# Expert choice kept as slots, two more expert groups computed early, and near expert weights copied on chip

### Which function is being tuned?

```python
s = jnp.einsum('thpd,pkd->thpk', q, sub_keys)
top_s, top_i = lax.top_k(s, PEER_TOPK)                     # 16 of 128, two sides
cand = top_s[:, :, 0, :, None] + top_s[:, :, 1, None, :]   # 16 x 16 sums
cand_idx = top_i[:, :, 0, :, None] * PEER_KEYS + top_i[:, :, 1, None, :]
best_s, best_pos = lax.top_k(cand.reshape(t, PEER_HEADS, -1), PEER_TOPK)
idx = jnp.take_along_axis(cand_idx.reshape(t, PEER_HEADS, -1), best_pos, axis=-1)
wts = jax.nn.softmax(best_s, axis=-1).astype(hx.dtype)
act = jax.nn.gelu(jnp.einsum('td,thkd->thk', hx, u[idx]), approximate=False)
return jnp.einsum('thk,thkd->td', wts * act, v[idx])
```

### What does the change do?

- The choice keeps the 16 chosen candidates of a head as slots: each one's value, its position among the 256 sums (from which come its two keys), and its weight. The 256 sums are made on GpSimd. The exponential runs over 16 slots in place of 256 candidates.
- A token's expert weights are now one product in place of two: a one-hot tile of the second keys against a tile that holds a slot's weight at its first key. The tiles lie in three buffers in place of four.
- The u products of groups 4 and 5 are done early too, in full float: 16 of their 128 products behind the early groups, 102 between the expert weights' products, 10 behind them. Their split u phases go, and so does the split of the modulated activations (`hp_split`) ahead of them.
- The weights of groups 0 and 1 are copied from the tile on chip; groups from 2 on are stored and loaded as before. The first rows of v are loaded earlier and into other places, and the first two pieces of group 0 are split during the weights' stage.

The diff, cut to its core (declarations and places of tiles are left out):

```diff
             for r in range(DC // LANES):
...
+                do.wait("dve", "less")
+                do("exp", nc.scalar.activation(slot_exp[:, r * LANES:(r + 1) * LANES, :], slot_exp[:, r * LANES:(r + 1) * LANES, :], ACT.Exp))
                 do.end()
...
-            for g in range(EARLY):
+            for g in range(IN_X):
...
-            pe.wait_ge(early_kept, EARLY)
+            pe.wait_ge(early_kept, IN_X - 1)
+            for n in range(DC):
+                late_product(pe, n)
             barrier(pe, "scores", "cand")
             do = Do(pe, st_mt, "pe")
...
+            for q in range(2):
                 for t in range(NT):
+                    last = nc.tensor.transpose(bank(0, q * T + t * P, P), slots_of(slot_row[q], t), ident)
+            do("rows", last)
+            for t in range(NT):
+                last = nc.tensor.transpose(bank(1, t * P, P), slots_of(slot_weight, t), ident)
+            do("weights", last)
+            do.end()
+
+        def late_product(pe, n):
+
+            g, r, c = IN_X + n // (GROUP * DC), n // DC % GROUP, n % DC
+            if c == 0:
+                pe.wait_ge(u_landed[r], g * 16 + 16)
+            if n == GROUP * DC:
+                S["mix"].upto(pe, "act", "weights", 0)
+            last = nc.tensor.matmul(bank(10 - 2 * g + r // 2, (r % 2) * T, T), ring[:, r, c * P:(c + 1) * P], hp[:, c, :], start=(c == 0), stop=(c == DC - 1))
+            if c == DC - 1:
+                last.then_inc(early_made, 1)
+
+        def choose_pool(pool):
+            for r in range(DC // LANES):
+                do = Do(pool, st_cand, "pool", r)
+                S["top"].upto(pool, "dve", "indices", 2 * r + 1)
+                if r:
+                    do.wait("dve", f"i0_{LANES - 1}", r - 1)
+                for l in range(LANES):
+                    head = r * LANES + l
+                    do(f"sum{l}", nc.gpsimd.tensor_tensor(
+                        cand[:, l, :].rearrange("p (a b) -> p a b", b=TOPK), topv[:, 2 * head, :][:, :, None].to_broadcast([P, TOPK, TOPK]),
+                        topv[:, 2 * head + 1, :][:, None, :].to_broadcast([P, TOPK, TOPK]), ALU.add))
+                do.end()
...
             for r in range(DC // LANES):
                 do = Do(dve, st_cand, "dve", r)
                 head = [r * LANES + l for l in each_lane]
+                do.wait("pool", f"sum{LANES - 1}")
                 for l in each_lane:
+                    do(f"m0_{l}", nc.vector.max(slot_value[:, head[l], 0:8], cand[:, l, :]))
                 do.own()
                 for l in each_lane:
+                    do(f"r0_{l}", nc.vector.match_replace(crest[:, l, :], slot_value[:, head[l], 0:8], cand[:, l, :], -BIG))
                 for l in each_lane:
+                    do(f"i0_{l}", nc.vector.max_index(slot_at[:, head[l], 0:8], slot_value[:, head[l], 0:8], cand[:, l, :]))
+                do.own()
                 for l in each_lane:
+                    do(f"m1_{l}", nc.vector.max(slot_value[:, head[l], 8:16], crest[:, l, :]))
                 do.own()
                 for l in each_lane:
+                    do(f"i1_{l}", nc.vector.max_index(slot_at[:, head[l], 8:16], slot_value[:, head[l], 8:16], crest[:, l, :]))
+                these = slice(r * LANES, (r + 1) * LANES)
+                do("less", nc.vector.tensor_tensor(slot_exp[:, these, :], slot_value[:, these, :], slot_value[:, these, 0:1].to_broadcast([P, LANES, TOPK]), ALU.subtract))
+                do.own()
+                do("bits0", nc.vector.tensor_scalar(side_bits[0][:, these, :], slot_at[:, these, :], 4, None, ALU.logical_shift_right))
+                do("bits1", nc.vector.tensor_scalar(side_bits[1][:, these, :], slot_at[:, these, :], TOPK - 1, None, ALU.bitwise_and))
+                do.own()
+                for q in range(2):
+                    do(f"side{q}", nc.vector.tensor_copy(side[q][:, these, :], side_bits[q][:, these, :]))
+                do.own()
+                for q in range(2):
+                    do(f"same{q}", nc.vector.tensor_tensor(picks[q], sides_of(r, q), iota[:, 0:TOPK][:, None, :].to_broadcast([P, LANES * TOPK, TOPK]), ALU.is_equal))
+                do.own()
+                for q in range(2):
+                    do(f"pick{q}", nc.vector.tensor_tensor(picks_of(q), picks_of(q), keys_of(r, q), ALU.mult))
+                do.own()
+                for q in range(2):
+                    do(f"row{q}", nc.vector.tensor_reduce(slot_row[q][:, these, :], picks[q], AX_X, ALU.add))
+                do.wait("act", "exp")
+                do("total", nc.vector.tensor_reduce(slot_sum[:, these, 0], slot_exp[:, these, :], AX_X, ALU.add))
...
         def expw_dve(dve):
+            S["mix"].upto(dve, "act", "weights", 0)
+            for r in range(NR):
+                if r >= NHOT:
+
+                    dve.wait_ge(weights_made, r - (NHOT - 1))
+                for n in range(NB4):
+                    t = r * NB4 + n
+                    nc.vector.tensor_scalar(hot_weight[r % NHOT][:, n, :], iota, by_slot[:, 0, t:t + 1], weight_by_slot[:, t:t + 1], ALU.is_equal, ALU.mult)
+                nc.vector.tensor_tensor(hot_key[r % NHOT], iota[:, None, :].to_broadcast([P, NB4, P]),
+                                        by_slot[:, 1, r * NB4:(r + 1) * NB4].rearrange("p (t o) -> p t o", o=1).to_broadcast([P, NB4, P]), ALU.is_equal).then_inc(hot_made, 1)
+                if r in AHEAD_REST:
+                    remainder(dve, AHEAD_REST[r], AHEAD_REST[r], v_source(0, AHEAD_REST[r]))
 
         def expw_pe(pe):
+            for r in range(NR):
+                pe.wait_ge(hot_made, r + 1)
+                if r >= 4:
+                    pe.wait_ge(weights_kept, r - 3)
+                for n in range(NB4):
+                    last = nc.tensor.matmul(bank(4 + r % 4, n * P, P), hot_key[r % NHOT][:, n, :], hot_weight[r % NHOT][:, n, :], start=True, stop=True)
+                last.then_inc(weights_made, 1)
+                for n in range(LATE[0] + (LATE[1] - LATE[0]) * r // NR, LATE[0] + (LATE[1] - LATE[0]) * (r + 1) // NR):
+                    late_product(pe, n)
+            for n in range(LATE[1], 2 * GROUP * DC):
+                late_product(pe, n)
 
         def expw_act(act):
+            for r in range(NR):
+                q, first = divmod(r * NB4, 64)
+                if q >= 2 and first == 0:
 
                     act.wait_ge(w_stored[q % 2], 16)
+                act.wait_ge(weights_made, r + 1)
+                nc.scalar.activation(ewf[q % 2].rearrange("p (i t) -> p t i", t=64)[:, first:first + NB4, :],
+                                     bank(4 + r % 4).rearrange("p (t i) -> p t i", i=P), ACT.Copy).then_inc(weights_kept, 1)
+                if r % 16 == 15:
+
+                    act.wait_ge(weights_kept, r + 1)
+                    nc.scalar.activation(ring[:, 0:2, D + T * q:D + T * q + T], ewf[q % 2][:, 0:2 * T].rearrange("p (k n) -> p k n", n=T), ACT.Copy).then_inc(near_kept, 1)
...
         def experts_pe(pe):
-            u_pe(pe, EARLY, 0)
             residual_pe = Do(pe, st_res, "pe")
...
         def weigh(dve, g, k):
 
-            dve.wait_ge(wexp_landed[k], (g // 2) * 16 + 16)
+            if g < 2:
+                dve.wait_ge(near_kept, 4)
+            else:
+                dve.wait_ge(wexp_landed[k], (g // 2) * 16)
...
+            for s in range(GROUP):
+                after_early_row(IN_X, s)
+                load_u_row(IN_X + 1, s)
+                if s == 1:
+                    store_w(0)
+            store_w(1)
+            for s in range(3):
+                after_early_row(IN_X + 1, s)
+                load_v_row(0, s)
+                if s == 1:
+                    store_w(2)
+            sp.wait_ge(w_stored[0], 32)
+            load_v_row(0, 3)
+            load_v_row(1, 2)
+            store_w(3)
+            after_early_row(IN_X + 1, 3)
+            for s in (0, 1, 3):
+                load_v_row(1, s)
+            sp.wait_ge(w_stored[1], 32)
+            sp.wait_ge(w_tail_stored, 16)
+            load_w(2, 0)
+            for s in range(3):
+                load_v_row(2, s)
+            load_w(3, 1)
+            sp.wait_ge(gact_split, 2)
+            load_v_row(2, 3)
+            for s in range(GROUP):
+                products_used(0 if s < 3 else 1, s)
+                load_v_row(3, s)
+            load_w(4, 0)
```

More of the change, by code:

```diff
@@ L698, in build @@
         st_top = stage("top", 2 * DC // LANES, dve=lanes("m0_", "rest", "i0_", "m1_", "i1_") + "indices")
-        st_cand = stage("cand", DC // LANES, dve=lanes("sum", "m0_", "r0_", "neg", "m1_", "r1_", "chosen", "masked", "total") + "inv " + lanes("out"),
-                        act=lanes("exp"))
-        st_mt = stage("mix", 1, dve="idx0 idx1", pe="idx " + " ".join(f"m{b}" for b in range(8)), act="idx " + " ".join(f"m{b}" for b in range(8)))
+        st_cand = stage("cand", DC // LANES, dve=lanes("m0_", "r0_", "i0_", "m1_", "i1_") + "less bits0 bits1 side0 side1 same0 same1 pick0 pick1 row0 row1 total inv weight",
```

(128 more changed lines are left out.)

260 lines of the change are left out of this document (91 added, 169 removed).

### Where does the old version spend its time?

How to read it: one execution, slowest core, us unless ns; L and a number is a source line. 1 busy time by engine, 2 the same in 40 slices (tenths; PEclk the granted TensorE clock), 3 DMA queues, 4 the chain that set the end, 5 groups by cost and what they waited for, 6 DMA issues and landing times. The chain is left out here.

```text
span 4297.4 us, 65841 instructions
## 1 busy us (share of the span) xinstructions
PE 4141.5 (96%) x27264; PEld 3696.2 (86%) x27264; DVE 2935.3 (68%) x4581; ACT 2043.3 (48%) x3266; POOL 0.2 (0%) x4
## 2 busy tenths in 40 slices
PE   8999989999999999999999999999999999999998
PEld 8999968999998896787778999898788888888886
DVE  8888654676777783557766654897676666767666
ACT  5444564444453343465554443176455555545454
POOL 0000000000000000000000000000000000000000
PEclk9999999999999999999999999999999999999999
DMA  8888543377755542300003644426545455454552
GB/s 312 323 314 323 195 138 118 130 246 282 284 186 196 184 159 75 107 17 1 1 30 123 210 158 161 166 106 240 228 170 232 183 211 205 183 222 178 226 191 98
DMA packets 136925, 764.39 MB, mean 178 GB/s; under 512 B 12352, under 2 KB 30016, under 8 KB 67392
## 3 DMA queue, kind: packets, MB, share of 16 engines
q1 hardware_dynamic: 136640, 760.32, 48.3%
HBM read 737.20 MB, written 23.07 MB: 177 GB/s over the span
## 5 line engine op out<-in xcount | busy, mean ns | idle before, releaser
L3605 PE MATMUL ps<-pieces,gact_parts 128*128 128x512 f32 x3072 | 705.6, 390 | 9.6 <-issue 5.9
L3605 PEld LDWEIGHTS ps<-pieces,gact_parts 128*128 128x128 f32 x3072 | 574.9, 188 | 132.6 <-issue 7.0
L3577 PE MATMUL ps<-hp_parts,pieces 128*128 128x512 f32 x1792 | 635.8, 399 | 4.3 <-DVE pieces L3702 4.3
L876 PE MATMUL ps<-x_rounded,ring_rounded 128*128 128x256 f32 x1952 | 546.1, 280 | 0.0
L3702 DVE TENSOR_TENSOR pieces<-ring,pieces 128x512 fp32r<-128x512 f32 x464 | 320.8, 692 | 269.8 <-ACT pieces L3643 269.3
L3579 PE MATMUL ps<-hp_parts,pieces 128*128 128x256 f32 x1792 | 504.0, 281 | 0.0
L3643 ACT ACTIVATE pieces<-ring 128x512 fp32r<-128x512 f32 x464 | 293.3, 632 | 351.3 <-PE ps L3579 262.0
L3643 ACT ACTIVATE pieces<-area 128x512 fp32r<-128x512 f32 x496 | 311.6, 630 | 307.9 <-PE ps L3605 197.5
L3702 DVE TENSOR_TENSOR pieces<-area,pieces 128x512 fp32r<-128x512 f32 x496 | 341.1, 689 | 156.9 <-ACT pieces L3643 148.2
L3577 PEld LDWEIGHTS ps<-hp_parts,pieces 128*128 128x128 f32 x1792 | 337.7, 188 | 88.1 <-DVE hp_parts L3741 4.5
L876 PEld LDWEIGHTS ps<-x_rounded,ring_rounded 128*128 128x128 f32 x1952 | 369.7, 189 | 0.0
(11 more groups left out here) (551 smaller groups left out, 9315.3 us busy)
## 6 DMA issues: line engine op xcount, KB each, us to landing
ring<-u_dram SPq DMA_DIRECT2D x128, 1024.0 KB, 6.1
area<-v_dram SPq DMA_DIRECT2D x124, 1024.0 KB, 8.9
ring<-w_mod_dram SPq DMA_DIRECT2D x96, 1024.0 KB, 7.2
ring<-w_mg_dram SPq DMA_DIRECT2D x80, 1024.0 KB, 4.8
ring<-w_z_dram SPq DMA_DIRECT2D x77, 1024.0 KB, 5.1
ring<-w_branch_dram SPq DMA_DIRECT2D x80, 512.0 KB, 3.8
ring<-w_out_dram SPq DMA_DIRECT2D x32, 1024.0 KB, 5.1
ring<-w_y_dram SPq DMA_DIRECT2D x20, 1024.0 KB, 4.9
```

What stands on the lines that cost most here:

```text
L876: return nc.tensor.matmul(out, rest, hn_rounded[:, k, :], start=False, stop=last)
L3577: both = nc.tensor.matmul(bank(s).rearrange("p (a t) -> p a t", t=T), piece[:, b, 0, k * P:(k + 1) * P], hp2[:, :, c, :], start=(j == 0 an ...
L3605: last = nc.tensor.matmul(out, gact[:, k, ga, s, t * P:(t + 1) * P], piece[:, b, va, :], start=(s == 0 and w == 0), stop=(s == GROUP - 1 a ...
```

### How long did it take before?

| | |
|---|---|
| median of 3 timed executions | 4298.11 us (4292.68 to 4299.74) |
| the profiled execution | 4299.3 us, its span 4297.4 us |
| PE (TensorE) busy | 4141.5 us, 96% |
| PEld (weight loads) busy | 3696.2 us, 86% |
| DVE (VectorE) busy | 2935.3 us, 68% |
| ACT (ScalarE) busy | 2043.3 us, 48% |
| POOL (GpSimd) busy | 0.2 us |
| mean granted TensorE clock | 0.987 of full speed |
| HBM read, written | 737.20 MB, 23.07 MB |

### Faster or slower?

The changed kernel takes 4220.87 us (median of 4, 4218.24 to 4224.01), the kernel before on the same chip 4297.3 us (4292.68 to 4299.74).

The account below looks back on a forecast made before the run. The prediction took TensorE to bound the kernel nearly everywhere and set the end of each touched stage. Its terms, -46 - 15 + 3 - 5 + 2 = -61 us, gave 4237 us, range 4222 to 4260.

Parts of the forecast that it names:

- Two u phases removed: Split u phases of groups 4 and 5: removing them saves 2 x 23.0 = 46 us of TensorE time.
- Weights' stage and the step behind it: Expert weights' stage gives some 15 us, ending at about 112 us; idle time and fallen clock behind it give 5 us.
- premise that TensorE sets the end of every stage touched here: Whole kernel: TensorE bounds it nearly everywhere and was taken to set the end in each stage touched.
- VectorE's tensor_scalar of 128 columns: VectorE in the weights' stage: 0.22 to 0.28 us each, so 1.55 to 1.8 us per four tokens.
- The choice: Choice on VectorE ahead of the weights' stage: ends about 8 us later, six transposes replace 36, net +3 us.
- Five v phases in a row: V phases behind the weights' stage: they want 4 MB per 21 us beside the stores, costing +2 us.
- Near weights copied on chip: Behind the weights' stage: near weights need no store and reload, so idle time and fallen clock mostly go, -5 us.
- The way to a slower kernel: Tensor_scalar stays 0.35 us, choice ends 20 us later, five v phases wait 8 us each: about 4305 us; slower chance 0.03.

### Why was the prediction right in its direction and 15 us short?

The main cause of the gain: the u products of two groups, which took two split phases of 22.55 us each (45.1 us of pure TensorE time), now run between the expert weights' products, in a stage that VectorE's one-hot tiles set. With 112 of their 128 products left out, that stage took 104.7 us; with all of them, 104.8 us. TensorE's own work there is just under it: with most of VectorE's one-hot tiles of the second keys left out it took 100.7 us, and with both left out 69.7 us.

- **Two u phases removed, 46 us forecast.** Right: 45.1 us from the steady pairs of phases. The forecast split a pair of 44.4 us into 21.3 for v and 23.0 for u, from the records in a stretch of 20 us; five v phases without waits took 108.9 us, which makes 21.8 and 22.55.
- **Weights' stage and the step behind it, 15 + 5 us forecast.** Nearly right in the sum: from the first weights' product to the first product of the groups' phases it went from 127.5 to 110.5 us, 17.0 less, and the first u phase behind it had lost 2.1 us to the lower clock, which makes 19.1. The forecast had TensorE at 108 us and VectorE at 99 to 117 (its own terms make 115), and took about 112; VectorE took 104.8, and TensorE alone would have 100.7. So its premise that TensorE sets the end of every stage touched here does not hold for this one. Its 128 us for the stage before already held the idle 4.3 us behind it, which were then counted once more among the 5. It gave as the reason for the 5 us that near weights need no store and reload. That is not what the trace shows: TensorE waited there for the split of the modulated activations and of the u pieces, begun by ScalarE at 2926.1 us, when its last eviction was done, and by VectorE after it. This wait went with the u phase. Part of the 17.0 us is the clock, which had no term: over the first 20 us of the stage it was 0.83 before, behind 5.2 us of idle TensorE, and 1.00 after, behind 2.6 us. By the records (135 in 18.30 us of busy TensorE, where 172 take 20.00) that is an estimated 2.6 us. No run makes the weights in two products again, so how the rest divides between the product that went and VectorE's cheaper tiles is not shown; both engines were nearly full there before (20.00 and 19.57 of 20 us).
- **VectorE's tensor_scalar of 128 columns, 0.22 to 0.28 us estimated.** Right: four of them start 0.26 us apart and, with the tile of 0.67 us, repeat every 1.63 us. The Trainium skill ("VectorE: DVE Perf Modes", the section on the fixed extra latency per instruction) gives 0.96 GHz and a measured fixed term of about 150 cycles, from single copies; an estimate from that page is 0.22 us in its 2x mode and 0.29 us without. The trace has 0.33 us for a single one, above both. In the stage the spacing of 0.26 us counts, which is shorter because neighbours overlap.
- **The choice, +3 us forecast.** The stretch from the scores to the first weights' product took 120.9 us in place of 121.3, so this term missed by 3.4 us. The forecast had the choice on VectorE end 8 us later, and TensorE waiting for it, so that 16 of the u products could run there for nothing. VectorE's chain ended only 3 us later (2789.4 us against 2786.3), and TensorE did not wait for it: it was still on full-float products until 2791.2 before, and until 2796.7 now. So the 16 products lay on the path. With 14 of them left out (and most of the others) the stretch took 114.7 us, 6.2 less. They were paid for by the step between: from TensorE's last full-float product to the first weights' product it took 10.5 us with 36 transposes and their evictions, and takes 3.2 us with six. The sums' move to GpSimd (16 sums of 0.59 us each) lay off the path, since VectorE's chain ended 7 us before TensorE was free.
- **Five v phases in a row, +2 us forecast.** This is the step that failed, by sign and by size. The forecast looked for what the new order might add to the traffic and took the old order as free of waits. The kernel before had two stalls for rows of v, where two v phases in a row shared one place: 93.8 us for four phases of 21.8 (6.6 us lost), and 73.6 us from the last u product to the end, where 67.0 are enough (6.6 us). The change gave these rows other places and earlier requests, so 13.2 us of waiting went where 2 us were to come: 15.2 of the 18.2 us by which the spans' difference exceeds the forecast. With these two loads made to wait again, the changed kernel's span came out at 4233.2 us in place of 4218.2, and the two stretches 6.7 and 9.6 us longer. The first stall could be read off the slices of 20 us ahead of time (TensorE busy 16.45 of 20 us at a clock of 0.91, 3020 to 3040 us), and part of the second lay in the last 197 us, where TensorE was busy for 179.81 (a stretch that also holds the last norm); the sum had no term for either.
- **Near weights copied on chip.** The forecast put it inside the 5 us that TensorE lost behind the weights' stage. In the old order the copy would have taken nothing from the wait there, which was not for the weights; its worth is in the new one. With the weights of the first two groups stored and loaded back, the first group began 28.8 us behind the stage in place of 5.7, and the time rose to 4246.31 us (ratio to the kernel before 0.9899, against 0.9824). Before, a u phase of 24.6 us stood there and hid the round trip; the change took that phase away, so it needed the copy.
- **The way to a slower kernel, 4305 us at a chance of 0.03.** None of its three conditions came: the short tensor_scalar started every 0.26 us and not every 0.35, the choice ended 3 us later and not 20, and the five v phases waited for no row where 8 us each were supposed. Its own terms, put into the forecast's sum, make 4309 us.

In sum: 45.1 (two phases) + 17.0 (weights' stage and the step behind it) + 2.1 (lower clock in the first u phase) + 13.2 (the two stalls for rows) + 0.4 (choice) + 1.4 (ahead of all that the change touches) = 79.2 us between the two profiled spans, and 76.4 between the medians. The last term is chance: that part of the span differs by up to 10 us between executions.

### What carries over to other kernels?

Look for stages in which another engine is the bound and move work of the busiest engine in between: here leaving most of the moved products out shortened the stage by 0.1 us, since with all of them TensorE needs 100.7 us and VectorE 104.8. With two engines so close, one engine's cut alone gains no more than the distance between them, here 0.1 and 4.1 us, and both cuts together gained 35.1. What is put outside that stage is paid for: 14 products ahead of it cost 6.2 us. When a phase is taken out, ask which transfers it hid; here it hid a store and a reload worth 25.7 us. Look which wait ends a gap before naming its cause: the 4.3 us of idle TensorE behind the weights' stage were not the reload. And count the waits of the old order before pricing the new one: here, where two phases in a row loaded into one place, the second waited for its first row and then for each following one.

### What did the runs show of the hardware that had not been expected?

- Four rows of 1 MB asked for only when their place is free cost a phase 6.6 us, and not the 12 us until the last is there, since the first row's pieces are worked on meanwhile. From the issue (3015.90 us) to ScalarE's start on the first row it took 5.0 us and the next two rows' starts came 2.5 us apart (3020.91, 3023.37, 3025.86 us). The Trainium skill ("DMA: Bandwidth & Descriptors", the part on the two cost components) has 2.0 us fixed and 436 GB/s, fitted to transfers issued by way of GpSimd, by which 1 MB is estimated at 4.4 us; the trace, whose transfers are issued by SyncE, is close to it, 0.6 us over.
- TensorE took in 204 more matmul records within the same length of the stage (104.8 us with all of them, 104.7 with most left out) and still had 4 us to spare: it shows 20.00 busy of 20 us with them and 15 without. A busy share of 100% did not say which engine was the bound.
- Even three engines can be full together: with both cuts TensorE, VectorE and ScalarE showed 20.00, 20.00 and 19.28 of 20 us.
